# Four column groups of TensorE for the four pages of a decode row's value product

**Profile.** The page is one execution under the profiler, slowest core; times in us unless marked ns, Lnnn a source line. Parts: engine busy times, 40 slices in busy tenths (PEclk is TensorE's granted clock), DMA queues, the critical chain, the costliest instruction groups (busy, mean ns, idle before and its releaser), DMA issues. The chain is left out here.

```text
span 1573.3 us, 22571 instructions
## 1 busy us (share of the span) xinstructions
PE 1257.1 (80%) x8931; PEld 1097.9 (70%) x8931; DVE 605.7 (38%) x1165; ACT 438.7 (28%) x1018; POOL 161.9 (10%) x129
## 2 busy tenths in 40 slices
PE   2799999987999837888842998947997963888890
PEld 1799999986999737777732998835335963777770
DVE  2322133349322331111116369879665332111115
ACT  4323244442212400000006443327444240000001
POOL 0300000004000020000011035551000002000002
PEclk9899999999999758999985999968998955999995
DMA  8562322221222126888881256561452204788855
GB/s 242 213 256 87 100 81 81 83 91 56 82 81 81 54 109 224 321 319 323 320 269 68 81 173 217 203 247 54 161 183 85 81 0 179 297 322 321 323 218 200
DMA packets 113408, 270.88 MB, mean 172 GB/s; under 512 B 11094, under 2 KB 69742, under 8 KB 105134
## 3 DMA queue, kind: packets, MB, share of 16 engines
q1 hardware_dynamic: 92768, 230.77, 41.3%
q0 software_dynamic: 9424, 33.13, 5.6%
q10 hardware_dynamic: 11142, 5.96, 1.4%
HBM read 225.43 MB, written 44.40 MB: 172 GB/s over the span
## 5 line engine op out<-in xcount | busy, mean ns | idle before, releaser
L999 PE MATMUL ps<-hT_parts,wh 128*128 128x260 f32 x1280 | 367.6, 287 | 0.0
L1145 PE MATMUL ps<-U,ring 128*128 128x128 f32 x2048 | 240.9, 279 | 44.4 <-DVE U L1604 44.4
L1145 PEld LDWEIGHTS ps<-U,ring 128*128 128x128 f32 x2048 | 235.1, 195 | 52.1 <-issue 33.5
L999 PEld LDWEIGHTS ps<-hT_parts,wh 128*128 128x128 f32 x1280 | 247.1, 193 | 0.0
L997 PE MATMUL ps<-x_parts,wh 128*128 128x260 f32 x768 | 220.1, 287 | 8.7 <-ACTq L764 7.9
L998 PE MATMUL ps<-x_parts,ring_parts 128*128 128x260 f32 x768 | 217.8, 284 | 0.0
L1366 DVE TENSOR_TENSOR ring_parts<-ring,wh 128x1024 fp32r<-128x1024 f32 x80 | 97.9, 1224 | 249.4 <-ACT wh L725 249.4
L997 PE MATMUL ps<-V_parts,wh 128*128 128x260 f32 x512 | 148.4, 290 | 7.3 <-DVE U_parts L1482 4.3
L997 PEld LDWEIGHTS ps<-x_parts,wh 128*128 128x128 f32 x768 | 145.9, 190 | 9.1 <-ACTq L764 8.0
L998 PE MATMUL ps<-V_parts,ring_parts 128*128 128x260 f32 x512 | 147.0, 287 | 0.0
L998 PEld LDWEIGHTS ps<-x_parts,ring_parts 128*128 128x128 f32 x768 | 145.7, 190 | 0.0
(11 more groups left out here) (249 smaller groups left out, 1761.1 us busy)
## 6 DMA issues: line engine op xcount, KB each, us to landing
ring<-in_w_e_gate SPq DMA_DIRECT2D x32, 1024.0 KB, 4.9
ring<-in_w_e_up SPq DMA_DIRECT2D x32, 1024.0 KB, 7.7
ring<-in_w_e_down SPq DMA_DIRECT2D x32, 1024.0 KB, 8.6
ring<-in_w_uv SPq DMA_DIRECT2D x24, 1024.0 KB, 5.5
U<-slots_dram SPq DMA_DIRECT2D x32, 512.0 KB, 5.6
slots_dram<-U SPq DMA_DIRECT2D x32, 512.0 KB, 9.0
ring<-in_cache_k SPq DMA_DIRECT2D x32, 512.0 KB, 4.4
ring<-in_cache_v SPq DMA_DIRECT2D x32, 512.0 KB, 5.1
```

What stands on the lines that cost most here:

```text
L999: ins = pe.matmul(to, wh[:, chunk % 2, c, :], rhs_l(c, half), start=False, stop=last and c == DC - 1)
L1145: ins = pe.matmul(ps[:, 2 + q, f * SLOTS:(f + 1) * SLOTS], w[:, c, (f % 2) * P:(f % 2 + 1) * P], xsT[:, q, c, :], start=c == 0, stop=c == ...
```

**Starting point.**

| | us |
|---|---|
| median of 3 executions | 1572.93 |
| lowest, highest | 1572.87, 1575.43 |
| the profiled execution's span | 1573.3 |
| TensorE busy in the span | 1257.1 (80%) |
| VectorE busy in the span | 605.7 (38%) |
| ScalarE busy in the span | 438.7 (28%) |
| share of the chain that ended last, L1285 | 4% |

**Reference program.**

```python
def diff_attention(q, k_parts, v_parts, q_pos, k_pos, lam, slopes):
    qf = q.astype(F32) * (HEAD_DIM ** -0.5)
    s = jnp.concatenate([jnp.einsum('bqhmd,bkhmd->bmhqk', qf, k.astype(F32)) for k in k_parts], axis=-1)
    dist = (q_pos[:, None] - k_pos[None, :]).astype(F32)
    bias = jnp.where(dist >= 0, -slopes[:, None, None] * dist, MASK_VALUE)
    p = jax.nn.softmax(s + bias, axis=-1)
    a = p[:, 0] - lam * p[:, 1]
    splits = [int(c) for c in np.cumsum([k.shape[1] for k in k_parts])[:-1]]
    a_parts = jnp.split(a, splits, axis=-1)
    o = jnp.einsum('bhqk,bkhv->bqhv', a_parts[0], v_parts[0].astype(F32))
    for a_i, v_i in zip(a_parts[1:], v_parts[1:]):
        o = o + jnp.einsum('bhqk,bkhv->bqhv', a_i, v_i.astype(F32))
    return o
```

**Modification.** The products of the four pages no longer accumulate in rows 0 to 3 of a PSUM bank. Page c goes to rows 32c to 32c+3 of the same bank, each with `start` and `stop` set. VectorE's mask and fold then run over all 128 partitions, with a constant `pick` (1 where the partition modulo 32 is the head's number, else 0). The fold's result is 128 x 128 for each half. The sixteen transposes at the end become matmuls with `pick` as the moving operand, which sum the four pages' rows and turn them in one operation.

```diff
-                  ("iota99", NEG), ("first", NE), ("eid", NE), ("tile", OVF)]:
+                  ("iota99", NEG), ("first", NE), ("eid", NE), ("tile", OVF), ("pick", 4)]:
...
+    put("pick", p % 32 == np.arange(4)[None])
...
-        dmk = hTflat[0:4, 1040:1040 + 512]
-        dor = take(hTflat, 1552, (2 * NB, P))[0:4]
+        dmk = hTflat[:, 1040:1040 + 512]
+        dor = take(hTflat, 1552, (2 * NB, P))
...
                     for c in range(PAGES):
-                        ins = pe.matmul(ps[0:4, 5, :], daT[:, c, 4 * n:4 * n + 4],
+                        ins = pe.matmul(ps[32 * c:32 * c + 4, 5, :], daT[:, c, 4 * n:4 * n + 4],
                                         ringslot(VP0 + 2 * b + c // 2, (2, D))[:, c % 2, half * 512:(half + 1) * 512],
-                                        start=c == 0, stop=c == PAGES - 1)
+                                        start=True, stop=True)
                     ins.then_inc(dec_pv, 1)
             pe.wait_ge(dec_diag, 2 * NB)
             for n in range(2 * NB):
-                ins = pe.transpose(ps[:, 4, 4 * n:4 * n + 4], dor[:, n, :], ident[0:4, 0:4])
+                ins = pe.matmul(ps[:, 4, 4 * n:4 * n + 4], dor[:, n, :], c_["pick"], start=True, stop=True)
...
                     link(e, e.tensor_tensor(dmk.rearrange("p (h d) -> p h d", h=4),
-                                            ps[0:4, 5, :].rearrange("p (h d) -> p h d", h=4),
-                                            ident[0:4, 0:4].unsqueeze(2).broadcast_to([4, 4, P]), ALU.mult))
+                                            ps[:, 5, :].rearrange("p (h d) -> p h d", h=4),
+                                            c_["pick"].unsqueeze(2).broadcast_to([P, 4, P]), ALU.mult))
```

**Estimate beforehand.** The prediction took TensorE to bound the value-product stretch, and VectorE after the change: 1.5 us a step x 16 = 24 us saved, 1572.9 - 24 + 1 = about 1550, taken as 1551 us for lost clock; range 1544 to 1563 us.

**Outcome.** The kernel now needs 1.5% less time.

The changed kernel takes 1552.17 us (median of 4 executions, 1550.31 to 1553.66) against 1572.9 us before (4 executions). The ratio is 0.9852 with a 95% interval of 0.983 to 0.9875: 1.5% or 21 us faster, inside the range and 1.2 us from the time that was forecast.

The account below looks back on a forecast made before the run.

Parts of the forecast that it names:

- The overlap: Value products: records in different column groups overlap fully, so a half's eight records take 0.9 to 1.3 us instead of 3.59.
- The bound moved to VectorE: Attention steps: VectorE, not TensorE, then sets the step, 3.9 us against 5.4, saving 24 us over sixteen.
- its small waits: Attention steps: VectorE's waits on top of 3.4 to 3.5 us of work, giving 3.9 us a step.
- half-way case: Value products: column groups overlap only two at a time, about 1558 us; no chance of its own given.
- 128 partitions cost VectorE what 4 did: Mask (679 ns) and fold (1029 ns): time goes by elements of a partition, so 128 partitions cost the same.
- The tail: End of the stretch: sixteen transposes (1.09 us) become f32 matmuls of two records each, about 1 us more.
- a little lost clock: Whole kernel, no place named: allowance that takes the forecast from about 1550 to 1551 us.
- strongest counter-case: Value products: column groups don't overlap, only the longer tail is left, 1574 us; no chance of its own given.

**Why the prediction was right, and which two of its terms were off.**

**The main cause.** The kernel is 21 us faster (1572.9 to 1552.17 us) because the f32 products of the four pages, sent to four column groups of TensorE, run at the same time: the eight records of half a decode row take 1.04 us instead of 3.59, and the step of the attention pipeline around them goes from 5.5 to 3.6 us, sixteen times. With the same kernel but all four pages written to one column group, each still without accumulation, the eight records took 3.59 us again and the kernel 1578.38 us, where the kernel before took 1575.86 on the same chip. So it is the overlap of the groups and not the end of the accumulation. With two groups the records took 1.89 us. Not shown apart is whether records to different places of one group could overlap as well.

**The overlap was argued from the score products, and it held.** The forecast took it that four records of 512 columns in two row groups cost 1.06 us, where one behind the other they would cost 1.8, and gave 0.9 to 1.3 us for the eight records in four column groups. Measured was 1.04. The factors are 3.59 / 1.04 = 3.45 with four groups and 3.59 / 1.89 = 1.90 with two. The Trainium skill, "TensorE: Matmul & The Clock Gate", section "Measured speedup vs the span model", reports 2.38x for three column tiles with M = 32 and N = 512. These traces agree that column tiles overlap; their factors are for two and four groups with four output rows each.

**The bound moved to VectorE, as forecast, but at a lower step: the term was 6 us too small.** The forecast put 3.9 us a step, VectorE's 3.4 to 3.5 us of work and "its small waits", against 5.4 before, and so a saving of 24 us. The step came to 3.60 us against 5.5, and the sixteen halves with their masks take 55.5 instead of 86.2 us: 30.6 saved. Of the 0.4 us a step that were missed, 0.3 are waits that VectorE did not have and 0.1 is the step before, which was 5.5 us. VectorE is busy for 24.02 us in 25 (some 3.46 us a step), so its waits are about 0.14 us a step: TensorE's 1.04 us mostly lie under VectorE's softmax. That VectorE sets the step is shown by halving its fold: 438 ns less of it made the step 0.42 us shorter and the kernel took 1545.19 us. With two groups TensorE still set the step, at 3.89 us, and the kernel took 1554.39 us (both on the chip where the kernel before took 1575.86); the forecast had put that half-way case at 1558 us, though its own terms (5.4 - 3.6 + 1.9 = 3.7 us of TensorE, under the 3.9 of VectorE) leave the step at 3.9 us and the kernel at 1551. In the Trainium skill's "TensorEngine Tiling (Array Packing)", section "PSUM Bottleneck", it says that after a 4x speedup the copy out of PSUM may become the bottleneck; here the trace agrees in part: the bound is VectorE, but of its 3.46 us a step only the mask (0.68) and the scaling of the scores (two of 0.28 to 0.68 us each) read PSUM; the rest is the fold and the rest of the softmax.

**128 partitions cost VectorE what 4 did, as forecast.** The mask went from 679 to 683 ns, the fold from 1029 to 1034.

**The tail was sized at 1 us and costs 5.5, and the lower clock adds 1.3.** The forecast saw that sixteen transposes become thirty-two records, and priced the new ones like the old. Two things were missed. First the price of a record: with 128 partitions of weights and the clock high (in the kernel that wrote all pages to one column group), the thirty-two took 3.48 us (0.109 each) where the sixteen transposes of 4 partitions took 1.09 (0.068 each), which is 2.4 us more. At the lower clock the difference is larger: with the transposes put back, they took 1.81 us where the sums took 6.63. Second the clock: TensorE's granted clock fell from 1.00 through 0.78 to 0.50 ahead of the sums, and they took 6.63 us, another 3.2. Ahead of the fall TensorE had been busy for 19.77 us in 25, where it was 24.34 before, and then for 0.55 us in two. What made it fall stays open. The gap behind the last value product alone does not account for it: in the kernel before TensorE was busy for 2.30 us in the 4 us of 1188 to 1192 and kept 1.00, and with two column groups it was busy for 22.98 us in 25 and 2.71 in the last 4, and its clock fell. It fell ahead of the records at the end in all four kernels whose value products overlapped, and stayed in the two whose products did not. The prompt's last transposes and last value product were slower at the lower clock as well (1.13 us against 0.67, and 2.07 against 1.16), and the way from the last mask to the sums grew by 1.3 us. The forecast had one microsecond for "a little lost clock", in no place of its own.

**The two errors cancelled.** By the traces the sum is -30.6 + 1.3 + 5.5 + 0.4 = -23.4 us, where the forecast had -24 + 1 + 1 = -22. The medians differ by 20.7 us; the 2.7 us between are scatter of single executions. So that the time came out within 1.2 us is luck, to the size of these terms and of that scatter; the direction and the mechanism are not. The strongest counter-case, column groups that do not overlap because they write one bank and each f32 matmul is two records, had 1574 us, and was refuted by the 1.04 us.

**The gain carried to the end.** The distances from the output projection's first product to the end of the span are the same in both traces (364.4 before, 364.3 after).

**What to carry to other kernels.**

When several f32 products with few output rows each (here 4) are summed over an accumulation in the same rows of PSUM, look whether the chain of waits (the work that the end of the run waited for) has TensorE alone in that place. If so, send them to rows 0, 32, 64 and 96 and sum later, and size the gain by the next busy engine, since two groups already brought 19 of 23 us here. Price the later sum as full matmuls with 128 partitions of weights, at either clock (3.48 us at the upper, 6.63 at the lower here), since the change can move the clock behind it: the sums cost 6.63 us here, and with the transposes of before in their place (the sum over pages left out) the same stretch was 5.8 us shorter. The sum might be placed where TensorE idles during the steps, or left to another engine; neither was tried, so what it would win is not shown.

**What the runs showed of the hardware.**

Four column groups wrote four row bands of one PSUM bank at the same time, and each f32 matmul's two records did not hold back the next page's: eight records in 1.04 us, where in one column group a record starts every 0.45 us (3.59 / 8).

TensorE's granted clock stayed at its upper level, 1.00 (2.4 GHz), while TensorE was busy for 19.77 us of 25, and fell to 0.50 (1.2 GHz) behind a stretch of 2 us with 0.55 us of work and one of 2 us with 1.56. With two column groups it fell behind a stretch of 4 us with 2.71 us of work, and in the kernel before it stayed at 1.00 through 4 us with 2.30. The load of weights for a record with 128 partitions took 192 ns at the upper level and 333 ns at the lower one; for the transposes, with 4 partitions, it took 136 and 219.
